# One inference step of a hybrid decoder on 8 cores: the weight loads of the next attention head asked for at three steps instead of at one

## The chip, the cores and the metric

The kernel runs on one Trainium2 chip, as one program on all 8 cores. There is no exchange between cores: each takes one prompt sequence of 2048 tokens and 16 of the 128 decode samples, and all read the same weights. Cores 0 to 3 are on one die, cores 4 to 7 on the other. The metric is the device time of the slowest core, in microseconds (us).

## The reference, cut to what matters

One layer with three branches, then a final norm. Only branch A matters for the change:

```python
xn = rms_norm(x, norm_mix_g)
z  = xn @ w_in                       # q|k|v|g|gu|gv|a_ret|a_gm, 10240 columns
# branch A: retention, 4 heads, key dim 256, value dim 512, chunks of 128 tokens
scores = einsum(q_c, k_c) * intra_decay
o      = scores @ v_c + (q_c @ state) * q_decay
state  = chunk_decay * state + (k_c * k_decay)^T @ v_c
branch_ret = (silu(g) * head_rms(o)) @ w_ret_o
# branch B: u * (tril(W_s) @ LN(v) + b), @ w_gm_o
m = sigmoid(a_ret) * branch_ret + sigmoid(a_gm) * branch_gm
h = x + m @ w_o
h = h + (silu(hn @ w_gate) * (hn @ w_up)) @ w_down      # hidden 2816
```

For each of the 16 decode samples and each head the same rule runs with one token: a state of 256 x 512 f32 (512 KB) is read, updated, used once and written back. On each core that is 64 states in and 64 out, 32 MB each way.

## The kernel before

The program is written engine by engine, with semaphores by hand; nothing is scheduled by a tool. Stage 1 is a loop over `N = 64` steps, `n = 16*h + c`: head `h` of 4, chunk `c` of 16. "The second step of a head" is `c == 1`. One step does the score matmuls of a chunk, the v projection of the next chunk (L316, 8 matmuls), the output and state matmuls (L465, L470, L478), the g projection of the next chunk (L316), at ten steps of a head half a q/k projection of the next block of 3 or 4 chunks (`qk_pair`, L309, 16 matmuls), and the update of one sample's state (L507 on TensorE, two matmuls per step and always the last TensorE work of a step). In head 0 each step also normalises and transposes one more tile of x, 8 chunks ahead (Square on ScalarE L722, norm on VectorE L991, transposes L287, copy L728). Stage 2 (40 units `a_unit`) projects the retention output; then come the gMLP branch, the merge and the FFN.

Three engines ask for the transfers, each in its own program order:

- SyncE (SP): in step n the next x tile (L1418, head 0 only), the transposing move of the gated output of step n-1 into GT (L1446), the store of sample state n-1 (L1439), the load of sample state n+1 (L1433), and at every third or so the cos/sin table of the next block (L1424, which waits until the rotary multiplications of the block before are done). The states live in three buffers `SD`: `st_load(n+1)` waits until the store of state n-2 has landed. The state loaded in step n is used by VectorE L1022 in step n+2 (and the state matmul L478 of that step waits for L1022). The x tiles live in three buffers `XB`.
- ScalarE: constants only.
- GpSimd (POOL): every weight load, through one function `load_w` (L1298). A weight tile has 1024 rows x 512 columns, 2 MB of f32 in HBM, written as bf16 (1 MB) to one of six buffers `W0` to `W5`, taken in turn (`n_w[0] % 6`). Before a load GpSimd waits until the tile that was in this buffer has been used for the last time (`release`). Between loads GpSimd makes `ksel`, the sample's selected key (L1333), and the reciprocal root of each norm (`rstd`, L1314 and L1317).

A head needs three tiles: q and k together (two DMAs, 256 columns each), v and g. `load_head(h + 1)` is called at `c == 1` of head h. The tiles' first uses: q/k in the half projections at `c == 12` and `13`, v and g in the projections at `c == 15`. In the last head `load_ret_out(0)` stands at the same place; it loads the first two halves of `w_ret_o` and the a_ret columns, which stage 2 uses from step 63 on.

```python
        def load_head(h):
            load_w(("qk", h), [(w_in[:, C_Q + h * DK:C_Q + (h + 1) * DK], 0, 8), (w_in[:, C_K + h * DK:C_K + (h + 1) * DK], 256, 8)])
            load_w(("v", h), [(w_in[:, C_V + h * DV:C_V + (h + 1) * DV], 0, 8)])
            load_w(("g", h), [(w_in[:, C_G + h * DV:C_G + (h + 1) * DV], 0, 8)])
```

Of the kernel before, what the change touches and what calls it, by code (L numbers as in the profile page):

```python
# [17 lines left out]
H = 4  # L18
# [24 lines left out]
def trow(t):  # L43
    return NS if t == 0 else 128
# [60 lines left out]
def build_program():  # L105
# [1152 lines left out]
    def pool_program(eng):  # L1258
# [4 lines left out]
        def release(name):  # L1263
            k = name[0]
            if k == "qk":
                return qk_full, 10 * name[1] + 10
            if k == "v":
                return v_full, 16 * name[1] + 16
            if k == "g":
                return g_full, 16 * name[1] + 16  # L1270
            if k == "wro":
                return r_full, 20 * name[1] + 20
            if k == "ar":
                return ar_full, 20 * name[1] + 20
            if k == "gv":
                return gv_full, NT
            if k == "gu":
                return gu_full, 36 + 4 * name[1]
            if k == "agm":
                return ag_full, 20 * name[1] + 20  # L1280
            if k == "wgm":
                return b_full, 20 * name[1] + 20
            if k == "wo":
                return mo_full, NT
            if k in ("fg", "fu"):
                part, j = name[1], name[2]
                return (fg_full if k == "fg" else fu_full), GIDX[part, min(4 * j + 3, PARTS[part][1] // 128 - 1), 4]
            return dn_full, DIDX[name[1], NT - 1]

        def load_w(name, srcs):  # L1290
            i = n_w[0] % 6
            if n_w[0] >= 6:
                s, v = release(ORDER[n_w[0] - 6])
                if due(s, v):
                    eng.wait_ge(s, v)
            n_w[0] += 1
            for src, coff, nkc in srcs:
                eng.dma_start(out=W[i][:, 0:nkc, coff:coff + src.shape[1]], in_=src.rearrange("(kc p) n -> p kc n", p=128)).then_inc(d_w[i], 16)  # L1298

        def load_head(h):  # L1300
            load_w(("qk", h), [(w_in[:, C_Q + h * DK:C_Q + (h + 1) * DK], 0, 8), (w_in[:, C_K + h * DK:C_K + (h + 1) * DK], 256, 8)])
            load_w(("v", h), [(w_in[:, C_V + h * DV:C_V + (h + 1) * DV], 0, 8)])
            load_w(("g", h), [(w_in[:, C_G + h * DV:C_G + (h + 1) * DV], 0, 8)])

        def load_ret_out(j):
            for kh in range(2):
                load_w(("wro", j, kh), [(w_ret_o[kh * 1024:(kh + 1) * 1024, j * 512:(j + 1) * 512], 0, 8)])
            load_w(("ar", j), [(w_in[:, C_AR + j * 512:C_AR + (j + 1) * 512], 0, 8)])

        def rstd(n, p, col, eps, s_in, s_mid, s_out):  # L1310
            st = stat[0:p, col:col + 1]
            if due(s_in, n + 1):
                eng.wait_ge(s_in, n + 1)
            eng.tensor_tensor(out=st, in0=st, in1=eps[0:p, :], op=ALU.add).then_inc(s_mid, 1)  # L1314
            if due(s_mid, n + 1):
                eng.wait_ge(s_mid, n + 1)
            eng.tensor_tensor(out=st, in0=st, in1=mhalf[0:p, :], op=ALU.pow).then_inc(s_out, 1)  # L1317

        eps0 = cst[:, 140:141]
        load_head(0)  # L1320
        if due(mh_ok, 1):
            eng.wait_ge(mh_ok, 1)
        if due(d_cst, 48):
# [3 lines left out]
        for n in range(N):  # L1327
            h, c = divmod(n, NCH)
            if due(ksv_ok, h + 1):
                eng.wait_ge(ksv_ok, h + 1)  # L1330
            if due(skv_full, n - 1):
                eng.wait_ge(skv_full, n - 1)
            eng.tensor_scalar(out=ksel[n % 2][0:NS, :], in0=ksv[0:NS, :], scalar1=eye[:, c:c + 1], scalar2=None, op0=ALU.mult).then_inc(ksel_ok, 1)  # L1333
            if h == 0 and c + XAHEAD < NT:
                i = c + XAHEAD
                rstd(i, trow(i), i % 4, eps0, x_sq, x_ve, x_rs)
            if c == 1 and h > 0:
                rstd(h - 1, NS, 8, eps0, os_sq, os_ve, os_rs)
            rstd(n, 128, 4 + n % 4, cst[:, 136 + h:137 + h], o_sq, o_ve, o_rs)
            if c == 1:  # L1340
                if h + 1 < H:
                    load_head(h + 1)
                else:
                    load_ret_out(0)
        rstd(3, NS, 8, eps0, os_sq, os_ve, os_rs)
        load_ret_out(1)
        for j in range(2):
            load_w(("gv", j), [(w_in[:, C_GV + j * 512:C_GV + (j + 1) * 512], 0, 8)])
        for j in range(2):
# [180 lines left out]
    with nc.Block() as block:  # L1530
        @block.tensor
        def _(eng):
            pe_program(eng)

        @block.scalar
        def _(eng):
            act_program(eng)

        @block.vector
        def _(eng):  # L1540
            dve_program(eng)

        @block.gpsimd
        def _(eng):
            pool_program(eng)

        @block.sync
        def _(eng):
            sp_program(eng)
# [48 lines left out]
```

## Time and profile before

| | us |
|---|---|
| median of 3 runs (1584.46 to 1596.69) | 1587.05 |
| the profiled execution | 1578.31 |
| its span, first to last instruction, of the slowest core (core 5) | 1576.8 |
| spans of cores 0 to 7 | 1560.0, 1576.6, 1570.5, 1562.2, 1558.5, 1576.8, 1563.8, 1574.6 |
| TensorE busy on core 5 | 1480.5 (94%) |
| stage 1 on core 5, until the last step's L507 | 616.3 |

The rows below are of core 5 unless they say otherwise. A timeline row gives the start in us from the span's start, the duration in us, the engine, the line, the operation, the tiles and how many, and in brackets how long the engine was idle before it and what ended that. A row of waits gives who waited for whom, the sum in us, the times and the longest one. SPq and POOLq are the queues from which SyncE and GpSimd issue DMAs; the third column of a DMA row is the time of issuing, not of the transfer, and "us to landing" is the time from issue to landing.

### The profile page before, as it was taken

The page shows a single profiled execution, that of the slowest core. Times are in us where ns is not written, and L with a number is a line of the kernel's source. Part 1 is how long each engine was busy: PE and PEld are TensorE (multiplying, and loading weights), DVE is VectorE, ACT ScalarE, POOL GpSimd, SP SyncE. Part 2 cuts the span into 40 slices and gives each one's busy share as a digit, 9 for nine tenths or more (in the row PEclk, how much of TensorE's full clock was granted, in tenths as well). Part 3 has the DMA queues.
Part 4 walks back from the last instruction along what each step waited for, and adds up shares of the span by engine and source line. Part 5 has one row for each costly group of instructions (what it writes and reads, how often), then busy time and mean ns, then how long its engine had stood idle before and what let it go on. Part 6 is the DMA issues. An engine that isn't in the chain of part 4 may idle for free.

```text
span 1576.8 us, 23353 instructions; the slowest of 8 cores (1558.5 to 1576.8 us)
## 1 busy us (share of the span) xinstructions
PE 1480.5 (94%) x7960; PEld 729.9 (46%) x7960; DVE 706.1 (45%) x850; ACT 517.4 (33%) x913; POOL 240.5 (15%) x442
## 2 busy tenths in 40 slices
PE   2788999998999999999999979999999999999997
PEld 1333433433443334555545545545554555455543
DVE  1556666655666564111146664455224222322246
ACT  3356444454445445111144431135210111011122
POOL 2222222123122122000023320012000000000011
PEclk9899999999999999999999999999999999999999
DMA  9397579569756957422121063053233330330013
GB/s 184 113 201 232 138 167 239 152 181 159 216 153 165 233 156 194 84 47 34 20 37 28 1 120 57 13 121 95 53 54 54 54 54 3 52 54 1 1 57 160
DMA packets 136852, 163.05 MB, mean 103 GB/s; under 512 B 39264, under 2 KB 94944, under 8 KB 136736
## 3 DMA queue, kind: packets, MB, share of 16 engines
q1 hardware_dynamic: 84816, 114.71, 25.9%
q0 software_dynamic: 51488, 46.66, 20.1%
q8 instruction: 67, 1.10, 0.3%
q14 instruction: 49, 0.40, 0.1%
q10 hardware_dynamic: 432, 0.18, 0.1%
HBM read 155.63 MB, written 44.17 MB: 127 GB/s over the span
## 4 chain that ended last, share of the span: by engine, by line
PE 83%; DMA 8%; DVE 3%; issue 2%; ACT 2%; SPq 1%; POOL 1%; DVEq 0%; POOLq 0%; ACTq 0%
PE PS L316 11%; PE PS L700 10%; PE PS L685 10%; PE PS L689 10%; PE PS L377 7%; PE PS L309 6%; PE PS L641 4%; PE PS L365 4%; PE PS L604 3%; PE PS L545 3%; PE PS L598 3%; PE PS L559 3%; DMA MT<-st_in 3%; DMA rss<-MT 3%; DMA W<-w_in 2%
## 5 line engine op out<-in xcount | busy, mean ns | idle before, releaser
L316 PE MATMUL PS<-W,XT 128*128 128x512 bf16 (+1 forms) x1088 | 260.1, 383 | 0.8 <-ACT TM L742 0.7
L685 PE MATMUL PS<-XT,W 128*128 128x384 bf16 (+2 forms) x880 | 171.6, 338 | 0.3 <-ACT XT L936 0.3
L689 PE MATMUL PS<-XT,W 128*128 128x384 bf16 (+2 forms) x880 | 171.6, 338 | 0.0
L1244 DVE TENSOR_TENSOR MT<-PS,TM 128x384 bf16<-128x384 f32 (+2 forms) x110 | 64.7, 588 | 238.6 <-PE PS L689 235.1
L948 ACT ACTIVATE TM<-PS 128x384 f32<-128x384 f32 (+2 forms) x110 | 56.7, 515 | 346.2 <-PE PS L685 284.8
L700 PE MATMUL PS<-W,MT 128*128 128x512 bf16 (+1 forms) x748 | 162.3, 379 | 0.0
L316 PEld LDWEIGHTS PS<-W,XT 128*128 128x128 bf16 (+1 forms) x1088 | 102.2, 98 | 112.0 <-issue 10.6
L309 PE MATMUL PS<-XT,W 128*128 128x384 bf16 (+2 forms) x640 | 124.3, 350 | 4.9 <-DMA W<-w_in 4.9
L1314 POOL TENSOR_TENSOR stat<-stat,cstt 128x1 f32<-128x1 f32 (+1 forms) x119 | 25.9, 218 | 636.5 <-ACT TM L820 319.5
L377 PE MATMUL PS<-GT,W 128*128 128x384 bf16 (+2 forms) x640 | 118.2, 338 | 0.0
L689 PEld LDWEIGHTS PS<-XT,W 128*128 128x128 bf16 x880 | 86.1, 98 | 67.5
L685 PEld LDWEIGHTS PS<-XT,W 128*128 128x128 bf16 x880 | 85.9, 98 | 67.5 <-issue 0.7
L700 PEld LDWEIGHTS PS<-W,MT 128*128 128x128 bf16 (+1 forms) x748 | 72.3, 97 | 89.7 <-issue 2.6
L1096 DVE SCALAR_TENSOR_TENSOR TM<-TM,PS 128x1024 f32<-128x1024 f32 x60 | 73.2, 1219 | 80.5 <-PE PS L478 80.5
L309 PEld LDWEIGHTS PS<-XT,W 128*128 128x128 bf16 x640 | 64.4, 101 | 62.1 <-issue 13.0
L1253 DVE TENSOR_TENSOR GT<-PS,GT 128x1024 f32<-128x1024 f32 x48 | 58.8, 1225 | 75.7 <-PE PS L700 75.7
L742 ACT ACTIVATE TM<-PS 128x512 bf16<-128x512 f32 x64 | 38.2, 597 | 151.8 <-PE PS L316 151.8
L377 PEld LDWEIGHTS PS<-GT,W 128*128 128x128 bf16 x640 | 62.6, 98 | 49.2 <-issue 0.2
L1051 DVE TENSOR_TENSOR MT<-PS,TM 128x384 bf16<-128x384 f32 (+2 forms) x40 | 23.5, 588 | 136.9 <-PE PS L377 136.9
L1022 DVE SCALAR_TENSOR_TENSOR MT<-MT,PS 128x1024 f32<-128x1024 f32 x64 | 77.6, 1212 | 11.7 <-DMA MT<-st_in 9.8
L598 PE MATMUL PS<-XT,W 128*128 128x384 bf16 (+2 forms) x320 | 63.5, 342 | 7.3 <-DVE MT L1171 7.3
L765 ACT CAST MT<-MT 128x1024 bf16<-128x1024 f32 x64 | 67.2, 1050 | 4.7 <-DVE MT L1022 4.7
(117 smaller groups left out, 1869.4 us busy)
## 6 DMA issues: line engine op xcount, KB each, us to landing
MT<-st_in SPq DMA_DIRECT2D x64, 512.0 KB, 5.6
rss<-MT SPq DMA_DIRECT2D x64, 512.0 KB, 3.8
W<-w_in POOLq DMA_DIRECT2D x16, 1024.0 KB, 25.0
W<-w_ffn_in POOLq DMA_DIRECT2D x10, 1024.0 KB, 10.2
GT<-xp SPq DMA_DIRECT2D x16, 512.0 KB, 8.9
TM<-xp SPq DMA_DIRECT2D x16, 512.0 KB, 3.5
yp<-TM SPq DMA_DIRECT2D x16, 512.0 KB, 2.6
TM<-cs SPq DMA_DIRECT2D x12, 384.0 KB, 8.1
```

The costliest lines, as they stand in the source:

```text
L309: ins = eng.matmul(PS[:, u, 0:e - a], w[:, kc, kk * 256 + u * 128:kk * 256 + (u + 1) * 128], XT[:, kc, a:e], start=(kc == 0), stop=(kc == 7))
L316: ins = eng.matmul(PS[0:e - a, bank, :], XT[:, kc, a:e], w[:, kc, :], start=(kc == 0), stop=(kc == 7))
L365: ins = eng.matmul(PS[:, ba, 0:e - a], w[:, kc, fl * 128:(fl + 1) * 128], XT[:, kc, a:e], start=(kc == 0), stop=(kc == 7))
L377: ins = eng.matmul(PS[:, br, 0:e - a], w[:, kc, fl * 128:(fl + 1) * 128], GT[:, kh * 8 + kc, a:e], start=(kh == 0 and kc == 0), stop=(kh = ...
L598: ins = eng.matmul(PS[:, ba, 0:e - a], w[:, kc, fl * 128:(fl + 1) * 128], XT[:, kc, a:e], start=(kc == 0), stop=(kc == 7))
L685: ins = eng.matmul(PS[:, pr[0], 0:e - a], w[:, kc, (fl % 4) * 128:(fl % 4 + 1) * 128], XT[:, kc, a:e], start=(kc == 0), stop=(kc == 7))
L689: ins = eng.matmul(PS[:, pr[1], 0:e - a], w[:, kc, (fl % 4) * 128:(fl % 4 + 1) * 128], XT[:, kc, a:e], start=(kc == 0), stop=(kc == 7))
L700: ins = eng.matmul(PS[0:e - a, pr[j], :], MT[:, kc, a:e], w[:, kc, :], start=(kc == 0), stop=(kc == nk - 1))
L765: eng.copy(out=SDb[n % 2], in_=SD[n % 3]).then_inc(sd_bf, 1)
L1022: STT(out=SD[n % 3], in0=SD[n % 3], scalar=GAM[n // NCH], in1=PS[:, 4:6, :], op0=ALU.mult, op1=ALU.add).then_inc(sst, 1)
L1096: STT(out=S, in0=S, scalar=CD[h], in1=PS[:, 4:6, :], op0=ALU.mult, op1=ALU.add).then_inc(s_up, 1)
L1244: TT(out=MT[:, un[2], a:e], in0=PS[:, pr[1], 0:e - a], in1=SL[gi % 3][:, 0:e - a], op=ALU.mult).then_inc(f_done, 1)
```

## The change

`load_head` is split in three functions, one for each tile, and `load_ret_out` in two. In each head GpSimd now asks for the q/k tile at `c == 1`, for the v tile at `c == 5` and for the g tile at `c == 9`, each behind the `rstd` of that step. In the last head the three tiles of stage 2 are asked for at the same three steps. The order of the tiles, their buffers and their release conditions are the same. The loads at the start (head 0) and after the last step stand where they stood.

```diff
-        def load_head(h):
+        def load_q(h):
             load_w(("qk", h), [(w_in[:, C_Q + h * DK:C_Q + (h + 1) * DK], 0, 8), (w_in[:, C_K + h * DK:C_K + (h + 1) * DK], 256, 8)])
+
+        def load_v(h):
             load_w(("v", h), [(w_in[:, C_V + h * DV:C_V + (h + 1) * DV], 0, 8)])
+
+        def load_g(h):
             load_w(("g", h), [(w_in[:, C_G + h * DV:C_G + (h + 1) * DV], 0, 8)])
 
-        def load_ret_out(j):
-            for kh in range(2):
-                load_w(("wro", j, kh), [(w_ret_o[kh * 1024:(kh + 1) * 1024, j * 512:(j + 1) * 512], 0, 8)])
+        def load_ro(j, kh):
+            load_w(("wro", j, kh), [(w_ret_o[kh * 1024:(kh + 1) * 1024, j * 512:(j + 1) * 512], 0, 8)])
+
+        def load_ar(j):
             load_w(("ar", j), [(w_in[:, C_AR + j * 512:C_AR + (j + 1) * 512], 0, 8)])
...
             if c == 1:
                 if h + 1 < H:
-                    load_head(h + 1)
+                    load_q(h + 1)
                 else:
-                    load_ret_out(0)
+                    load_ro(0, 0)
+            if c == 5:
+                if h + 1 < H:
+                    load_v(h + 1)
+                else:
+                    load_ro(0, 1)
+            if c == 9:
+                if h + 1 < H:
+                    load_g(h + 1)
+                else:
+                    load_ar(0)
         rstd(3, NS, 8, eps0, os_sq, os_ve, os_rs)
-        load_ret_out(1)
+        load_ro(1, 0)
+        load_ro(1, 1)
+        load_ar(1)
```

Only GpSimd's program moves. At the second step of the third head (`c == 1`, the loads of the fourth head's tiles) it stood, before, with L1314 and L1317 for `rstd`, L1298 for the loads and L1333 for `ksel`:

```order
L1314 TENSOR_TENSOR stat<-stat,cstt 128x1
L1317 TENSOR_TENSOR stat<-stat,mhalf 128x1
L1298 DMA W3<-w_in 128x8x256 x2
L1298 DMA W4<-w_in 128x8x512
L1298 DMA W5<-w_in 128x8x512
L1333 TENSOR_SCALAR TM<-TM,cstt 16x256
```

and now, from that step's load to the next step's (the lines are 5 and 7 further down: L1319 and L1322 for `rstd`, L1340 for `ksel`):

```order
L1322 TENSOR_TENSOR stat<-stat,mhalf 128x1
L1298 DMA W3<-w_in 128x8x256 x2
L1340 TENSOR_SCALAR TM<-TM,cstt 16x256
L1319 TENSOR_TENSOR stat<-stat,cstt 128x1
L1322 TENSOR_TENSOR stat<-stat,mhalf 128x1
```

Two DMAs are left in front of the `ksel` of the third step where four stood. At the sixth step of the same head there were no loads; now there is one:

```order
L1319 TENSOR_TENSOR stat<-stat,cstt 128x1
L1322 TENSOR_TENSOR stat<-stat,mhalf 128x1
L1298 DMA W4<-w_in 128x8x512
L1340 TENSOR_SCALAR TM<-TM,cstt 16x256
L1319 TENSOR_TENSOR stat<-stat,cstt 128x1
```

The tile of the tenth step (`W5`) stands in the same way behind that step's `rstd`, four steps further on.

## Rows read from the trace of the kernel before

**Rows 1.** The page: span, TensorE's busy time, the DMA engines' busy tenths in 40 slices.
```profile
span 1576.8 us, 23353 instructions; the slowest of 8 cores (1558.5 to 1576.8 us)
...
PE 1480.5 (94%) x7960; PEld 729.9 (46%) x7960; DVE 706.1 (45%) x850; ACT 517.4 (33%) x913; POOL 240.5 (15%) x442
...
DMA  9397579569756957422121063053233330330013
```

**Rows 2.** Timeline of core 5, TensorE: L507 at steps 2, 3, 5, 6, 57 and 63.
```profile
88.53 0.60 PE L507 MATMUL PS<-TM 16*128 16x512 bf16 x2
...
102.36 0.60 PE L507 MATMUL PS<-TM 16*128 16x512 bf16 x2
...
126.44 0.60 PE L507 MATMUL PS<-TM 16*128 16x512 bf16 x2
...
135.80 0.60 PE L507 MATMUL PS<-TM 16*128 16x512 bf16 x2
...
574.52 0.60 PE L507 MATMUL PS<-TM 16*128 16x512 bf16 x2
...
616.30 0.60 PE L507 MATMUL PS<-TM 16*128 16x512 bf16 x2
```

**Rows 3.** Waits of TensorE, core 5, windows 225:280, 362:412 (two rows) and 500:552.
```profile
PE PS L478 <- DVE MT L1022: 2.3, 2, 1.3
...
PE PS L478 <- DVE MT L1022: 2.7, 1, 2.7
PE PS L455 <- DVE TM L1067: 1.5, 1, 1.5
...
PE PS L478 <- DVE MT L1022: 2.4, 2, 1.4
```

**Rows 4.** Timeline of TensorE: the first wait for VectorE's L1022 in head 1.
```profile
253.91 0.59 PE L478 MATMUL PS<-TM 128*128 128x512 bf16 x2 [1.06 <-DVE MT L1022]
```

**Rows 5.** Windows of core 5: busy time per engine, PEclk, DMA share, GB/s.
```profile
77.00:117.00 40.00, 34.55 (x188) 15.07 (x185) 24.34 (x31) 21.26 (x34) 13.16 (x20) 0.96 1.17 204
...
300.00:360.00 60.00, 57.78 (x287) 23.94 (x287) 38.96 (x49) 29.48 (x52) 11.65 (x21) 1.00 0.57 161
```

**Rows 6.** Timeline of GpSimd around 76 us: the four DMAs of one burst.
```profile
76.31 3.62 POOL L1298 DMA_DIRECT2D W<-w_in  x4
```

**Rows 7.** DMA issues of the bursts at 76 us (two rows) and 229 us.
```profile
W<-w_in POOLq DMA_DIRECT2D x2, 1024.0 KB, 34.0
W<-w_in POOLq DMA_DIRECT2D x2, 512.0 KB, 15.3
...
W<-w_in POOLq DMA_DIRECT2D x2, 512.0 KB, 13.6
```

**Rows 8.** Timeline: an x load's issue, and ScalarE's Squares waiting for x tiles.
```profile
80.21 1.31 SPq L1418 DMA_DIRECT2D GT<-xp  x1
...
93.09 1.06 ACT L722 ACTIVATE GT<-GT 128x1024 bf16<-128x1024 f32 x1 [3.34 <-DMA GT<-xp]
...
117.98 1.06 ACT L722 ACTIVATE GT<-GT 128x1024 bf16<-128x1024 f32 x1 [4.86 <-DMA GT<-xp]
```

**Rows 9.** Spans by core: core 2.
```profile
core 2: 1570.5 us, clock 0.987
```

**Rows 10.** Timeline of core 2, TensorE: L507 at steps 2, 3 and 5.
```profile
87.02 0.60 PE L507 MATMUL PS<-TM 16*128 16x512 bf16 x2
...
103.35 0.60 PE L507 MATMUL PS<-TM 16*128 16x512 bf16 x2
...
125.44 0.60 PE L507 MATMUL PS<-TM 16*128 16x512 bf16 x2
```

**Rows 11.** Waits of TensorE on core 2, windows 225:280, 362:412 and 500:552.
```profile
PE PS L478 <- DVE MT L1022: 1.3, 2, 1.1
...
PE PS L478 <- DVE MT L1022: 1.5, 1, 1.5
...
PE PS L478 <- DVE MT L1022: 1.7, 2, 0.9
```

More of the change, by code:

```diff
@@ L1319, in pool_program @@
         eps0 = cst[:, 140:141]
-        load_head(0)
+        load_q(0)
+        load_v(0)
+        load_g(0)
         if due(mh_ok, 1):
```

## The prediction

> **What bounds the kernel now.** I read the page first. TensorE is busy 94% of the span, so the whole is bound by matmuls, and no more than its 96 us of idle time can be had [rows 1]. The DMA line under it has a pattern: a 9 in the slices of 39.4 us that begin at 79, 236, 355 and 512 us, and 5 to 7 between them. These are the places of the four bursts of weight loads, one for each head [rows 1].
>
> Next I read the steps of the loop, by the start of L507, which ends each step on TensorE. In head 0 an undisturbed step of this kind takes 135.80 - 126.44 = 9.36 us. Step 3 takes 102.36 - 88.53 = 13.83 us, 4.47 too much, and steps 4 and 5 together 24.08 us, 5.36 too much: 9.8 us in all [rows 2]. For heads 1 to 3 the waits of TensorE around the bursts give 2.3, then 2.7 + 1.5, then 2.4 us, 8.9 together [rows 3]. The state matmul L478 waits there for VectorE's L1022, which waits for a sample state. So core 5 loses 9.8 + 8.9 = 18.7 us to what happens in the 40 us behind each burst. In those 40 us the DMA share is 1.17 (queues overlapping on all 16 engines) against 0.57 in a stretch without weight loads, and there the loop runs without such waits [rows 5].
>
> **The change part by part.** Nothing is removed or added: the same 16 DMAs of stage 1 (four in each of four heads) move, on GpSimd alone.
>
> *Issue time.* Four DMAs take GpSimd 3.62 us from 76.31 us on, 0.9 each, and the `ksel` behind them can start at 79.9 [rows 6]. It is used by L507 of its step at 88.53 [rows 2], over 7 us later. So the 1.8 us less in front of it at the second step, and the 0.9 us more at the sixth and tenth, are hidden by that slack: 0. If the slack were gone, it would be two times 0.9 us per head, 7 us in all.
>
> *The second step, what stays.* The four DMAs of a burst land in order: the q/k pair after 15.3 us (13.6 in head 1), the v and g tiles after 34.0 in the median [rows 7]. So for the first 14 us or so the weight queue works on the q/k tile alone, and the two tiles behind it only make it longer. In these first 14 us the changed kernel is the same as before. In head 0 that matters: an x tile asked for at 80.21 us is there only at 93.09, 12.9 us later, and ScalarE, in whose order the scaled keys of the next chunk come behind that Square, waited 3.34 us for it [rows 8]. This loss of 4.47 us [rows 2] lies wholly within the q/k tile's time (76.3 to 91.6 us) and I keep it.
>
> The Trainium skill (DMA: Bandwidth & Descriptors, section Queues, rings and completion order) says that each DMA engine takes turns, packet by packet, between the queues that have work. By that rule the state and x transfers get the same turns whether one tile is queued on the weight queue or three, and only how long it stays filled counts, which agrees with keeping the 4.47 us; if the queued bytes counted instead, it would go too, and the gain would be that much larger.
>
> *The second step, what goes.* The second wait of head 0 (4.86 us of ScalarE for an x tile, at 117.98 us) is 41 us behind the burst's start, and lies in the two steps that are 5.36 us too long [rows 2, 8]; with the q/k tile alone the weight queue is empty some 25 us before it. It goes: 5.4 us. In head 1, whose burst starts at 229 us, the first wait of TensorE ends at 253.91, 25 us after it [rows 4]. A state has two steps (some 18 us) from its load's issue to its use, so it takes two slow turns in a row, a store and the load that waits for it, to be late. A queue filled for 14 us instead of over 30 makes one slow turn. I take 8.9 us as gone. Together 14.3 us.
>
> *The sixth and tenth step, what comes.* Each puts one tile, for about 14 us, between other transfers. The row nearest to it is the q/k pair of heads 1 to 3, behind which no wait shows in the first 20 us [rows 4]: 0. The upper bound is the only place where it did cost, 4.47 us, in head 0, where x tiles are read as well. The v tile at the sixth step of head 0 meets the x loads of its seventh, eighth and ninth steps. But the x tile that was late was one asked for just behind a cos/sin table, for which SyncE had waited; the next such one is asked for in the ninth step, two to three steps after the v tile, when that has landed. Eight tiles stand at new places, two in each head. I take 0.5 us for the v tile of head 0 and 0.1 us for each of the seven others, 1.2 us. Bounds: 0, by the nearest row, and 8 x 4.47 = 36 us.
>
> *Lateness of the tiles.* The tightest is the a_ret tile of the last head: asked for at step 57, used at step 63. From L507 to L507 that is 616.30 - 574.52 = 41.8 us [rows 2]; one tile takes 13.6 to 15.3 us beside the states, and the later ones of a burst 34.0 [rows 7]. Slack over 25 us: 0, and even at the burst's median it would be in time.
>
> *The sum.* Core 5: 1576.8 - 14.3 + 1.2 = 1563.7 us. The slowest core decides, so the others count. Core 2 keeps more: its step 3 takes 103.35 - 87.02 = 16.33 us, 6.97 too much, and the next two 22.09 - 18.72 = 3.4 too much [rows 10]; its waits in heads 1 to 3 are 1.3 + 1.5 + 1.7 = 4.5 us [rows 11]. From 1570.5 [rows 9] go 7.9 and come 1.2: 1563.8 us. So about 1564, a gain of 13 us, and core 5 is no longer alone at the end. The shortest core ends at 1558.5 [rows 1], so 18 us is all that levelling could give. The profiled execution took 1578.31 us, 1.5 more than its span: 1565.3, a factor of 0.992. Against the median of 1587.05 that is 1574.
>
> **The rivals.**
>
> *A, the whole loss goes.* The x tile of step 3 may be late because three tiles are queued, if the engines do work on several at once. For it: core 2 loses 6.97 us there and core 5 only 4.47 at the same queue, so it isn't a fixed price. Against it: the landing order. Then core 5 gains 18.7 and the slowest is some 1558 to 1560; 1587 - 18 = 1569. The runs of the median are also 6 to 18 us longer than the profiled execution; should that be longer bursts, this outcome comes by another way.
>
> *B, the loss comes back in pieces.* The bytes are the same, and each tile still occupies the queues. If the v tile of head 0 costs 3 us and each of the seven others 0.9, then 14.3 - 9.3 = 5 us are left: 1582.
>
> *C, slower.* The steps 6 and 9 of a head and the last ones of the last head have no q/k matmuls and are the shortest, so a state there has the least time from load to use. If a tile on the weight queue makes the state late in such a pair, TensorE waits at L478 each time. The price per load is at most about the longest single wait seen there, 2.7 us [rows 3], for seven tiles, and 4.47 us for the v tile of head 0: 23.4 us, and 23.4 - 14.3 = 9 us slower, some 1596; with two such waits per tile it is 28. It decides from 14.3 / 8 = 1.8 us per moved tile on. Against it: no wait shows in the first 20 us of a burst in head 1 [rows 4].
>
> *D, it doesn't do what it says.* The waits may belong to the second step itself, where the cos/sin table and the states collide, with the tiles behind only by chance. Then nothing changes: 1587. Against it: a table is loaded five times a head, and only the burst's place has a DMA share over 1.
>
> **How the numbers follow.** Forecast 0.50, A 0.24, B 0.16, C 0.05, D 0.05. A measurement of this kernel can tell about 1%, 16 us. A is over it, and of the forecast's case about a third (13 us plus what the median runs have more than the profiled one): 0.24 + 0.16 = 0.40 faster. C is slower, 0.05. The rest, 0.55, lies within 1%. The range runs from 1563, a gain of 24 (A with the longer losses of the median runs), to 1585, which takes in B and leaves out C and D.
>
> **What would show it.** Right: L507 from step 2 to 3 of head 0 still 13 to 14 us on core 5, steps 4 and 5 at 9.4; no wait of L478 for L1022 over 0.5 us around 240 to 540 us; each tile landing after 12 to 16 us; the slice digits of 9 gone; GpSimd's 3.62 us in pieces of 1.8, 0.9 and 0.9; all cores' spans within some 7 us. Wrong: step 3 back at 9.4 (A), waits of TensorE at the seventh, eighth, eleventh or twelfth step (B, C), or the old waits at the old places (D).

## The result and the profile after

The changed kernel takes 1561.9 us in the median, the kernel before 1585.8 us in the runs beside it. The ratio is 0.9842, with a 95% interval of 0.9815 to 0.987. In a second comparison it is 0.9865 (0.9845 to 0.9885). The medians are of all executions; the ratios leave out those in which the cores of a die showed a lower granted clock, some per cent slower whatever the kernel. So the change is worth 1.4 to 1.6%, some 21 to 24 us, where 13 us were forecast, and the median lies 1.1 us below the range.

The page after, its header and the same two lines as in [rows 1]:

```profile
span 1561.1 us, 23353 instructions; the slowest of 8 cores (1553.8 to 1561.1 us)
...
PE 1476.4 (95%) x7960; PEld 728.5 (47%) x7960; DVE 705.9 (45%) x850; ACT 516.9 (33%) x913; POOL 239.6 (15%) x442
...
DMA  9489679868867778341220083053143330330013
```

TensorE has the same work and 4 us less of busy time. The spans of the cores lay 18.3 us apart before; now it is 7.3 us. In the DMA line the bytes are the same but lie more evenly: between 79 us and the end of stage 1 the digits were 5 to 9, with 5s right beside 9s, and now they are 6 to 9. Two 9s are left, in the slices that begin at 117 and 234 us; the forecast had all of them gone.

The steps of core 5 by L507, to be held against [rows 2]: steps 2 to 6.

```profile
88.19 0.60 PE L507 MATMUL PS<-TM 16*128 16x512 bf16 x2
103.77 0.60 PE L507 MATMUL PS<-TM 16*128 16x512 bf16 x2
113.29 0.60 PE L507 MATMUL PS<-TM 16*128 16x512 bf16 x2
121.01 0.60 PE L507 MATMUL PS<-TM 16*128 16x512 bf16 x2
130.37 0.60 PE L507 MATMUL PS<-TM 16*128 16x512 bf16 x2
```

Step 3 is still long, 15.58 us. Step 4 takes 9.52 and step 5 7.72 us. The last number corrects the forecast: an undisturbed step 5 is not 9.36 us long but 7.7 (it has no q/k matmuls), so the kernel before lost 14.5 - 7.7 = 6.8 us in it. Its step 4 ended here:

```profile
111.90 0.60 PE L507 MATMUL PS<-TM 16*128 16x512 bf16 x2
```

The waits of TensorE on core 5 from 150 to 620 us, all that there are; the rows of L478 for VectorE's L1022 and of L455 from [rows 3] have no counterpart. (In the kernel before, the same window has 7.4 and 1.5 us of these and otherwise nearly the same rows.)

```profile
PE PS L478 <- ACT TM L806: 14.3, 55, 0.7
PE PS L445 <- DVE MT L1015: 1.3, 1, 1.3
PE PS L287 <- DVE GT L991: 0.8, 1, 0.8
```

The windows behind the second step of heads 0 and 1, to be held against [rows 5], and under them the second window in the kernel before (columns: busy time of PE, PEld, DVE, ACT and POOL, granted clock, DMA share, GB/s):

```profile
77.00:117.00 40.00, 35.64 (x185) 15.29 (x183) 24.20 (x31) 23.22 (x38) 10.74 (x19) 0.91 0.89 194
228.00:268.00 40.00, 38.82 (x199) 16.53 (x197) 24.86 (x31) 19.37 (x36) 9.30 (x16) 1.00 1.00 183
...
228.00:268.00 40.00, 37.14 (x190) 15.61 (x189) 25.09 (x33) 19.62 (x35) 12.72 (x20) 1.00 1.14 205
```

The share fell from 1.17 to 0.89 in the first and from 1.14 to 1.00 in the second. GpSimd's row of four DMAs [rows 6] is now three, in its timeline:

```profile
75.96 1.87 POOL L1298 DMA_DIRECT2D W<-w_in  x2
...
118.76 0.98 POOL L1298 DMA_DIRECT2D W<-w_in  x1
...
153.00 0.98 POOL L1298 DMA_DIRECT2D W<-w_in  x1
```

By the DMA issues of three windows (the last column is us to landing) the q/k pair lands after 14.2 us, where [rows 7] had 15.3, and the v and g tiles after 16.4 and 12.3, where they had 34.0:

```profile
W<-w_in POOLq DMA_DIRECT2D x2, 512.0 KB, 14.2
...
W<-w_in POOLq DMA_DIRECT2D x1, 1024.0 KB, 16.4
...
W<-w_in POOLq DMA_DIRECT2D x1, 1024.0 KB, 12.3
```

In heads 1 to 3 the same rows have 12.0 to 14.4 us. The x tile that was late in [rows 8] is late again, from the timelines of SyncE and ScalarE:

```profile
79.86 1.53 SPq L1437 DMA_DIRECT2D GT<-xp  x1
...
93.24 1.06 ACT L722 ACTIVATE GT<-GT 128x1024 bf16<-128x1024 f32 x1 [3.83 <-DMA GT<-xp]
```

13.4 us from issue to the Square, against 12.9 on this core with three tiles queued. That is one core in one execution each. Over all cores and all the profiles of this document, with one tile asked for at `c == 1` (24 core profiles, of three executions) the time is 10.2 to 13.7 us, and step 3 is at most 6.2 us too long. With two or three tiles (40 core profiles) it is 10.2 to 16.0 us, over 13.7 on 20 of them, and step 3 is up to 7.6 us too long. Core 0 in the second profile of the kernel before has 15.4 us:

```profile
75.81 0.89 SPq L1418 DMA_DIRECT2D GT<-xp  x1
...
91.18 1.06 ACT L722 ACTIVATE GT<-GT 128x1024 bf16<-128x1024 f32 x1 [5.82 <-DMA GT<-xp]
```

So the tiles queued behind the q/k tile do make this x tile later on some cores, and the change takes a part of the loss of step 3 away too. Core 2, the worst at this place in the first profile [rows 9, 10], lost nothing there this time (L507 at steps 2 and 3, then its Square):

```profile
86.06 0.60 PE L507 MATMUL PS<-TM 16*128 16x512 bf16 x2
95.53 0.60 PE L507 MATMUL PS<-TM 16*128 16x512 bf16 x2
...
87.94 1.06 ACT L722 ACTIVATE GT<-GT 128x1024 bf16<-128x1024 f32 x1 [0.66 <-DMA GT<-xp]
```

### The profile page after: what moved, and what is told of

It is laid out like the page before. It is cut to its first block, busy times and chain, and to the rows that moved or that the text cites. A ratio compares the mean times of both kernels' runs of the same rounds, so it can differ in the third digit from the quotient of the medians.

```text
span 1561.1 us, 23353 instructions; the slowest of 8 cores (1553.8 to 1561.1 us)
## 1 busy us (share of the span) xinstructions
PE 1476.4 (95%) x7960; PEld 728.5 (47%) x7960; DVE 705.9 (45%) x850; ACT 516.9 (33%) x913; POOL 239.6 (15%) x442
## 4 chain that ended last, share of the span: by engine, by line
PE 90%; DMA 2%; issue 2%; DVE 2%; ACT 2%; POOL 1%; SPq 0%; ACTq 0%; POOLq 0%; DVEq 0%
PE PS L316 14%; PE PS L700 10%; PE PS L685 10%; PE PS L689 10%; PE PS L309 7%; PE PS L377 7%; PE PS L641 4%; PE PS L365 4%; PE PS L604 3%; PE PS L598 3%; PE PS L545 3%; PE PS L559 3%; DMA GT<-xp 2%; PE PS L478 2%; PE PS L399 2%
## 5 line engine op out<-in xcount | busy, mean ns | idle before, releaser
L316 PE MATMUL PS<-W,XT 128*128 128x512 bf16 (+1 forms) x1088 | 258.5, 381 | 0.8 <-ACT TM L742 0.7
L316 PEld LDWEIGHTS PS<-W,XT 128*128 128x128 bf16 (+1 forms) x1088 | 101.8, 98 | 111.0 <-issue 9.3
L1319 POOL TENSOR_TENSOR stat<-stat,cstt 128x1 f32<-128x1 f32 (+1 forms) x119 | 25.3, 213 | 623.9 <-ACT TM L820 311.2
L309 PEld LDWEIGHTS PS<-XT,W 128*128 128x128 bf16 x640 | 64.2, 101 | 59.8 <-issue 10.3
L1022 DVE SCALAR_TENSOR_TENSOR MT<-MT,PS 128x1024 f32<-128x1024 f32 x64 | 77.5, 1210 | 1.9 <-PE PS L507 1.7
L1322 POOL TENSOR_TENSOR stat<-stat,mhalf 128x1 f32<-128x1 f32 (+1 forms) x119 | 67.1, 564 | 17.3 <-POOL stat L1319 0.4
## 6 DMA issues: line engine op xcount, KB each, us to landing
W<-w_ffn_in POOLq DMA_DIRECT2D x10, 1024.0 KB, 13.7
```

The costliest lines, as they stand in the source:

```text
L309: ins = eng.matmul(PS[:, u, 0:e - a], w[:, kc, kk * 256 + u * 128:kk * 256 + (u + 1) * 128], XT[:, kc, a:e], start=(kc == 0), stop=(kc == 7))
L316: ins = eng.matmul(PS[0:e - a, bank, :], XT[:, kc, a:e], w[:, kc, :], start=(kc == 0), stop=(kc == 7))
L1022: STT(out=SD[n % 3], in0=SD[n % 3], scalar=GAM[n // NCH], in1=PS[:, 4:6, :], op0=ALU.mult, op1=ALU.add).then_inc(sst, 1)
```

## The experiments

A common measure: the time from L507 of step 0 to L507 of step 63. It is 525.3 us where no step is too long (the last two kernels of the table). What a core needs beyond that is its loss. The table gives the slowest core of each profiled execution. Each ratio is to the kernel before on the same chip, where its median was 1582.5 to 1585.9 us.

| kernel | median us | ratio to before (95%) | slowest core: span, loss |
|---|---|---|---|
| before, first profile | 1585.8 | 1 | core 5: 1576.8, 20.7 |
| before, second profile | | | core 0: 1579.7, 28.4 |
| before, third profile | | | core 3: 1581.6, 25.9 |
| changed | 1561.9 | 0.9842 (0.9815 to 0.987) | core 5: 1561.1, 6.3 |
| changed, again | 1562.2 | 0.9865 (0.9845 to 0.9885) | core 4: 1561.2, 4.7 |
| spread in head 0 only | 1576.2 | 0.9951 (0.9933 to 0.9968) | core 2: 1574.6, 21.9 |
| spread in heads 1 to 3 only | 1571.6 | 0.9915 (0.9882 to 0.9947) | core 7: 1570.0, 14.5 |
| burst at `c == 5` | 1586.2 | 1.0001 (0.998 to 1.0021) | core 2: 1585.3, 30.8 |
| tiles at `c == 1, 1, 9` | 1573.5 | 0.9931 (0.9893 to 0.9968) | core 2: 1572.0, 18.8 |
| tiles at `c == 2, 3, 4` | 1581.7 | 0.9988 (0.9959 to 1.0017) | core 1: 1570.3, 15.8 |
| tiles at `c == 2, 4, 6` | 1564.4 | 0.9893 (0.9871 to 0.9915) | core 7: 1560.6, 5.4 |
| tiles at `c == 2, 5, 9` | 1557.9 | 0.9841 (0.9821 to 0.9861) | core 0: 1556.2, 0.0 |
| x tile first | 1558.5 | 0.9843 (0.9824 to 0.9862) | core 5: 1557.4, 0.0 |

Two ways of counting stand beside each other, in the expectations too: "the third step" of a head, as a place of a tile, is `c == 2`; "step 3", of a length or a loss, ends with the L507 of `c == 3`. The changed kernel's second comparison and the last two kernels of the table shared one chip.

**Which bursts pay.** Spread in one part of the loop and left as a burst in the other:

```diff
-            if c == 5:
+            if c == (5 if h == 0 else 1):
...
-            if c == 9:
+            if c == (9 if h == 0 else 1):
```

> Loads of the next head spread over steps 2, 6, 10 in head 0 only; in heads 1 to 3 all three tiles stay at the second step. Theory Q (waits come when the weight queue stays filled for over 20 us behind a burst, each burst for itself): in head 0 only step 3 is too long (13 to 15.6 us on most cores), steps 4 and 5 take 9.5 and 7.7 us; in heads 1 to 3 core 1, 5 or 7 keep waits of L478 for L1022 of 2 to 4 us a head. Faster than before by 6 to 12 us (some 1576). Theory S (the gain comes from cores staying in step after head 0, the later bursts only hit cores that are already late): no waits in heads 1 to 3 either, some 1562, as the changed kernel.

Measured 0.9951. Head 0 loses only in step 3, and heads 1 to 3 keep their waits, on core 2 (waits of TensorE, 150 to 620 us):

```profile
PE PS L478 <- DVE MT L1022: 8.1, 3, 2.9
PE PS L455 <- DVE TM L1067: 3.2, 2, 2.1
```

All eight cores have them, 7.7 to 12.2 us of the first kind each, also those that start stage 1 early. Theory S falls: a later burst hits a core whether or not it is late. In fact it hits more of them: by the lengths of their steps the eight cores lose 11.8 to 17.2 us in heads 1 to 3 here, while in the three profiles of the kernel before they lose 0 to 16.9, and ten of those 24 core profiles under 3.5. Why no core is spared here stays open.

```diff
-            if c == 5:
+            if c == (1 if h == 0 else 5):
...
-            if c == 9:
+            if c == (1 if h == 0 else 9):
```

> The opposite half: a burst at the second step of head 0, spread loads in heads 1 to 3. Theory Q: head 0 as before (steps 3 and 5 of 13 to 16 and 10 to 14.5 us), no waits of L478 for L1022 in heads 1 to 3; faster than before by 9 to 15 us (some 1573), and the gains of this kernel and of the one with head 0 alone add up to that of the whole change, 24 us. Theory S: waits of over 1 us remain in heads 1 to 3 and the gain is under 5 us.

Measured 0.9915, and none of the two waits on any core after 150 us. Head 0 loses as before; on core 7, L507 of steps 2, 3, 4 and 5:

```profile
88.18 0.60 PE L507 MATMUL PS<-TM 16*128 16x512 bf16 x2
104.82 0.60 PE L507 MATMUL PS<-TM 16*128 16x512 bf16 x2
114.71 0.60 PE L507 MATMUL PS<-TM 16*128 16x512 bf16 x2
129.33 0.60 PE L507 MATMUL PS<-TM 16*128 16x512 bf16 x2
```

16.6 and 14.6 us where 9.4 and 7.7 are due. The two halves give 0.49% and 0.85%, together 1.34%, against 1.58 and 1.35% for the whole change: they add up, as far as their intervals tell (0.3 to 0.7% and 0.5 to 1.2%).

**Place or length.** All three tiles together, elsewhere:

```diff
-            if c == 1:
+            if c == 5:
```

(and the v and g tiles there too.)

> All three tiles asked for at the sixth step of a head instead of the second. Theory Q: the waits move with the burst: L478 waits for L1022 by 1 to 5 us a head at steps 8 to 10, step 3 of head 0 is 9.5 us, and the time is within 10 us of before (1576 to 1590). Theory P (the place counts: at the second step the burst meets the cos/sin table and a late x tile): no waits over 0.5 us, 1555 to 1562.

Measured 1.0001. The step at `c == 3` of head 0 takes 9.4 us now, and the loss turns up four and five steps behind the new place: on core 3 the step at `c == 9` of head 0, the second of these rows, takes 21.1 us instead of 7.7.

```profile
138.28 0.60 PE L507 MATMUL PS<-TM 16*128 16x512 bf16 x2
159.34 0.76 PE L507 MATMUL PS<-TM 16*128 16x512 bf16 x2
```

and its waits from 170 to 620 us are

```profile
PE PS L478 <- DVE MT L1022: 8.0, 4, 4.9
PE PS L455 <- DVE TM L1067: 6.6, 2, 3.6
```

Theory P and rival D of the prediction fall: the burst takes its waits along.

**Two thirds of a burst.**

```diff
-            if c == 5:
+            if c == 1:
```

> Two tiles (q/k and v) at the second step, the third at the tenth. Theory Q: the weight queue is filled for some 25 us instead of 35 to 40; step 3 of head 0 stays long, step 5 of head 0 is longer than 7.7 by 0 to 4 us, in heads 1 to 3 waits for L1022 of under 1 us a head. Some 1562 to 1568. Theory B (the loss goes with the bytes queued together): two thirds of the loss, some 1577.

Measured 0.9931, between the two theories: 12 us less than before, half of the gain. On core 2 two waits of L478 for L1022, in heads 1 and 2, make 7.4 us, one of them 4.8:

```profile
PE PS L478 <- DVE MT L1022: 7.4, 2, 4.8
```

Theory Q put them under 1 us a head. So it isn't right that waits begin only when a whole burst is queued; two tiles already suffice for some cores (five of eight have over 3 us of this wait, two have 0 to 0.3). In head 0 step 5 is at its 7.7 us on every core, while step 3 is 6.7 to 7.5 us too long on five. Neither theory's number is met.

**Together, or too close.** One tile per step, in successive steps, and then in every second one:

```diff
-            if c == 1:
+            if c == 2:
...
-            if c == 5:
+            if c == 3:
...
-            if c == 9:
+            if c == 4:
```

> One tile at each of the third, fourth and fifth step, 9 us apart, less than the 12 to 16 us that one takes. Theory Q (only how long the weight queue stays filled without a gap counts, not that the tiles are asked for together): the queue is filled for 30 us or more, waits of L478 for L1022 come back in heads 1 to 3 (1 to 5 us a head, one or two steps later than with a burst at the second step), head 0 loses 3 to 10 us at its sixth to ninth step; some 1570 to 1582. Rival T (tiles asked for together are what hurts): as with the tiles at steps 3, 6, 10, some 1558.

Measured 0.9988 (0.9959 to 1.0017): nothing is gained though no two tiles are asked for together. Rival T falls. On core 1 the v and g tiles of head 0 land after

```profile
W<-w_in POOLq DMA_DIRECT2D x1, 1024.0 KB, 32.1
...
W<-w_in POOLq DMA_DIRECT2D x1, 1024.0 KB, 33.2
```

from issues at 91.2 and 100.6 us, so the queue doesn't run empty between 82.5 and 134 us, and the step at `c == 6` takes 20.7 us. In head 0 every core loses 5.4 to 11.3 us. In heads 1 to 3 the profile shows only 0 to 4.6 us on a core. But the profiled execution took 1571.85 us and the median one 1581.7; where the other 10 us are lost isn't shown.

```diff
-            if c == 5:
+            if c == 4:
...
-            if c == 9:
+            if c == 6:
```

(with the q/k tile at `c == 2`.)

> One tile at the third, fifth and seventh step, some 17 us apart, a little more than one tile takes. Theory Q: gaps between the tiles, no waits for L1022 over 0.5 us in heads 1 to 3, 0 to 3 us lost in head 0; 1557 to 1561. If backlog adds up over such short gaps: waits of 0.5 to 2 us a head, 1562 to 1568.

Measured 0.9893: no core waits for L1022 at all, but four cores lose 4.9 to 5.6 us in the step at `c == 6` of head 0. On core 0, SyncE's and ScalarE's timelines:

```profile
104.35 0.57 SPq L1443 DMA_DIRECT2D TM<-cs  x1
105.01 0.55 SPq L1437 DMA_DIRECT2D GT<-xp  x1
...
118.14 1.06 ACT L722 ACTIVATE GT<-GT 128x1024 bf16<-128x1024 f32 x1 [4.29 <-DMA GT<-xp]
```

It is the long step 3 of the changed kernel again, at another place: the tile is asked for in a step (`c == 4`) at whose end SyncE waits for the rotary, sends the cos/sin table and only then the x tile. On the four cores that lose 4.9 us or more this v tile takes 16.5 to 20.5 us to land, on the other four, which lose 0.8 to 2.0, 12.8 to 15.6. Theory Q said 0 to 3 us for head 0 and 1557 to 1561: it missed both. The time is that of its rival (1562 to 1568), but not the place, as nothing is lost in heads 1 to 3.

**The step that stayed long.** Three kernels on one chip.

> The changed kernel again, to be compared with the two runs beside it. 1560 to 1563, ratio to before 0.984 to 0.986; step 3 of head 0 is 13 to 16 us on most cores.

Measured 0.9865; the step at `c == 3` is long on six cores (12.9 to 14.0 us) and 9.4 and 9.6 on two.

```diff
-            if c == 1:
+            if c == 2:
```

> The q/k tile asked for at the third step of a head instead of the second, v and g as in the changed kernel. Theory X (the long step 3 of head 0 is the x tile asked for behind the cos/sin table while the q/k tile fills the queue): step 3 is 9.5 us on all cores and no other step of head 0 grows by over 1 us; 4 us less than the changed kernel, some 1557. Rival (any weight tile makes an x tile late): step 4 or 5 of head 0 grows by 3 to 5 us instead, same time as the changed kernel.

Measured 1557.9 us, 4.3 less than the changed kernel beside it. Every step of every core is at its undisturbed length, 9.4 us at `c == 3`; its slowest core, core 0, asks for the x tile at 81.01 us, 5.0 us ahead of the q/k tile (86.05), and the Square starts at 90.46 with no wait. The spans lie 4.2 us apart.

```profile
81.01 0.55 SPq L1437 DMA_DIRECT2D GT<-xp  x1
...
90.46 1.06 ACT L722 ACTIVATE GT<-GT 128x1024 bf16<-128x1024 f32 x1
```

The other way to the same end leaves the weight loads and moves the x load, in SyncE's program, ahead of the wait:

```diff
-            if h == 0 and c + XAHEAD + 1 < NT:
+            if h == 0 and c + XAHEAD + 1 < NT and c not in (2, 5, 8):
                 x_load(c + XAHEAD + 1)
...
+            if h == 0 and c in (1, 4, 7):
+                x_load(c + XAHEAD + 2)
             if qk_slot(n) == 1 and m + 2 < 20:
                 cs_load(m + 2)
```

> The changed kernel, with the x tile of SyncE's next step asked for ahead of the cos/sin table where SyncE waits for the rotary (three places of head 0); weight loads at steps 2, 6, 10. Theory X: the x tile is there in time though it meets the q/k tile, step 3 of head 0 is 9.5 us, some 1557. Rival (the q/k tile makes the state or the transposing move late as well, whatever the x tile does): step 3 stays over 11 us, 1560 or more.

Measured 1558.5 us. On core 5 the x tile goes out 5.75 us ahead of the table, and so also 2.5 us ahead of the q/k tile, which is asked for at 78.48. It is there in time; the step at `c == 3` takes 9.36 us:

```profile
75.97 0.83 SPq L1437 DMA_DIRECT2D GT<-xp  x1
78.48 1.86 POOL L1298 DMA_DIRECT2D W<-w_in  x2
...
81.72 0.57 SPq L1443 DMA_DIRECT2D TM<-cs  x1
...
91.83 1.06 ACT L722 ACTIVATE GT<-GT 128x1024 bf16<-128x1024 f32 x1
...
90.71 0.60 PE L507 MATMUL PS<-TM 16*128 16x512 bf16 x2
100.07 0.60 PE L507 MATMUL PS<-TM 16*128 16x512 bf16 x2
```

Theory X stands, by two edits in the programs of two engines. What they have in common is that the x tile is asked for ahead of the q/k tile (by 5.0 and 2.5 us), where in the changed kernel it comes 3.9 us behind it. In the first of them it still stands behind the table and is in time, so the table does no harm by itself: it only holds the x tile back until the q/k tile is on its way. No run has the x tile ahead of the table and behind the q/k tile. Both kernels beat the changed one by about 4 us.

**Was the first profile typical?** The kernel before, twice more, with nothing edited.

> The kernel before once more, for a second profile. Theory M (the first profiled execution was a mild one of its kind, the runs of the median lose more behind the bursts): the time is 1583 to 1590 and steps 3 to 5 of head 0 and steps 4 and 5 of heads 1 to 3 are too long by 24 to 28 us together on the slowest core, instead of 18.7; all other steps the same. Rival N (the difference of 8 us lies elsewhere, in the start or in stage 2): the same 17 to 20 us behind the bursts and a longer start or rest.

> A third profile of the kernel before. Theory M and rival N as for the second: 1583 to 1590 with 24 to 28 us behind the bursts on the slowest core, or the same 17 to 20 us and the rest elsewhere.

Measured 1581.26 and 1583.14 us. The slowest cores lose 28.4 and 25.9 us behind the bursts, not 20.7, and apart from that their time is that of every other kernel here: first L507 at 65.9 and 69.3 us (64.2 to 73.6 on all cores of all profiles), then from the last one to the end 960 and 961 (958.4 to 961.7). On core 0 of the second profile, L507 at steps 2, 3, 4 and 5, and the waits for L1022 from 150 to 620 us:

```profile
84.13 0.60 PE L507 MATMUL PS<-TM 16*128 16x512 bf16 x2
100.94 0.60 PE L507 MATMUL PS<-TM 16*128 16x512 bf16 x2
111.66 0.60 PE L507 MATMUL PS<-TM 16*128 16x512 bf16 x2
122.34 0.60 PE L507 MATMUL PS<-TM 16*128 16x512 bf16 x2
```

```profile
PE PS L478 <- DVE MT L1022: 10.4, 4, 4.2
```

Step 3 takes 16.8 us here. Theory M stands for the loss, N falls. (The first of the two times lies 1.7 us below the expected stretch.) The times are 3.0 and 4.8 us above the first profile, not 8.7; core 5 of the first, with its smaller loss, began stage 1 late, at 70.3 us. No execution at 1587 us was profiled. An estimate for one: with the start and the rest as long as in any profile here (73.6 and 961.7 us), a span of 1585.5 (1587.05 less the 1.5 of the first profile) leaves 1585.5 - 73.6 - 525.3 - 961.7 = 24.9 us of loss at the least. Over the 24 cores of the three profiles the loss runs from 5.6 to 28.4 us, and which cores lose most changes from one execution to the next.

## Why the prediction was wrong

The step that failed is *The second step, what goes*. Its mechanism held, but its term, 14.3 us, was mis-sized, and *The sum* carried it to the median. On the slowest cores of two more profiles of the kernel before it is 18 to 21 us. A second step was wrong in kind: *what stays* held that the loss of step 3 wouldn't change, and 1 to 3 us of it went too.

- *What bounds the kernel.* The waits behind the bursts do set the loss of stage 1: without them every step is at its undisturbed length and all cores end within 5 us of each other. The bound that I gave (18.7 us) was small, for two reasons. I took 9.36 us as the length of step 5, which is 7.7; that is 1.7 us (my own rival C names the sixth step of a head as one without q/k matmuls). And I counted only waits in heads 1 to 3: the lengths of the steps give 9.4 us instead of 8.9.
- *Issue time, 0.* Right: no matmul waits for a `ksel` in any kernel here, with one, two or four DMAs ahead of it.
- *The second step, what stays, 4.47 us.* Right in part: of the changed kernel's 16 core profiles 13 keep 3.5 to 6.2 us there, and none loses anything elsewhere. But I held that the first 14 us are the same in both kernels, and they aren't: the slowest cores of the second and third profile of before lose 7.5 and 7.4 us in step 3, the changed kernel's two slowest 6.2 and 4.7. The x tile takes up to 16.0 us with more tiles queued and at most 13.7 with one. Nor is it a fixed price of a core: core 2 lost 6.97 us, and 0.1 in the changed kernel.
- *What goes, 14.3 us.* All of it went: outside step 3 the changed kernel loses nothing. The size was wrong. In the first profile it was 16.2 us on core 5 (20.7 less 4.5), and on the slowest core of the other two profiles 18 to 21 us (28.4 less 7.5, 25.9 less 7.4). From loss to loss the slowest cores gain 19.6 to 23.7 us (25.9 and 28.4 before, 6.3 and 4.7 after), next to a measured gain of 21 to 24.
- *What comes, 1.2 us.* Measured 0: behind the eight tiles at new places no step of any core is longer. That needs the distances of this change; with tiles at `c == 2, 4, 6` it was up to 5.6 us in head 0, at `c == 2, 3, 4` nearly the whole gain.
- *Lateness of the tiles, 0.* Right: once stage 1 has begun, no matmul of any kernel here waits for a W tile.
- *The sum and the median.* I carried a gain of 13 us, read from one execution of 1578.31 us, over to a median of 1587.05 by the factor 0.992, as if the 8.7 us between them were spread over everything. At least 4.2 us of it are waits behind the bursts, by the estimate above (24.9 less 20.7), as the rest of the program takes nearly the same in each profile. A run of before is as slow as its unluckiest core, and the first profile was near the fastest of its kind (the runs of before begin at 1577.2 us).
- *The rivals.* A's time (1569) and its second way, longer bursts in the median runs, came nearest. Its own mechanism came only in part: step 3 stayed long on 13 of 16 core profiles, but shorter than on the worst cores before. The landing order that I set against A didn't settle it: the q/k pair does land first, and on half of the core profiles the x tile is still later with more tiles behind it. B and C did not happen, though the kernels with closer tiles show that such losses come at distances of 9 to 22 us. D fell with the moved burst.
- *The rule of the Trainium skill* (DMA: Bandwidth & Descriptors, section Queues, rings and completion order), that each engine takes turns between queues that have work: by it, as I read it, the x tile suffers as much from one queued tile as from three. The trace of core 5 agrees, with 13.4 us against 12.9; the profiles together don't, with at most 13.7 us for one tile and up to 16.0 for two or three. The measurements decide: what is queued behind counts as well, and what makes it count isn't shown.

Left open: why two cores of the same program, seconds apart, lose 6 or 28 us behind the same bursts. They pass the bursts at slightly different times, but no experiment here moved one core against another. In the three profiles of the kernel before, the nine core profiles that end the first step of head 1 before 217 us lose 0 to 3.1 us in heads 1 to 3, the fifteen later ones 3.4 to 16.9. That alone isn't the cause, as with the change in head 0 only all eight cores are there by 216.5 us, and each loses 11.8 or more. Open too is what the transfers compete for, as nothing here tells the DMA engines from the memory.

## What to carry to other kernels

Prefetches with slack are best asked for one at a time, with well over the landing time of one in between (here one took 7 to 19 us; requests 26 us or more apart cost nothing, 15 to 18 us apart nothing in heads 1 to 3, 18 to 22 us apart up to 5.6 us in head 0, 9 us apart as much as all at once), and not in the moment at which another queue sends something with little slack; find that one by its waits and send it first. Waits between transfers differ from core to core and from one execution to the next, and of 8 cores the slowest counts: size them from several executions and all cores, not from the slowest core of one. Take the undisturbed length of a step from the same step in another pass of the loop or another core, not from its neighbour.

## What the runs showed of the hardware

- Issuing can take longer while a weight tile is on its way. In the kernel with tiles at `c == 2, 4, 6`, core 0's SyncE needed 6.05 us for one x load, where 0.55 is usual, between the request for the v tile (100.86 us) and its landing 20.0 us later:

```profile
108.94 6.05 SPq L1437 DMA_DIRECT2D GT<-xp  x1
```

- A wait can cost more than its length. In the kernel before, TensorE on core 5 stood idle for 4.5 us until 119.7 us. The granted clock fell towards the end of this wait, from 1.00 (2.4 GHz) to 0.50 (1.2 GHz), and was back at 1.00 from 126 us on; two windows:

```profile
119.00:125.00 6.00, 4.24 (x16) 1.88 (x17) 3.08 (x3) 3.50 (x8) 3.18 (x5) 0.50 1.09 346
127.00:137.00 10.00, 9.77 (x59) 4.74 (x59) 7.61 (x10) 6.71 (x12) 2.52 (x5) 1.00 0.89 211
```

Eight matmuls of L316 that take 1.89 us elsewhere took 3.41 us there. The step that held the waits, this one and one of 1.0 us right behind it, was 6.8 us too long.
